# Multiplication written in memory order, and attention products moved ahead of a projection item

## What was changed

The multiplication of a dilated tile walks its 512 elements in the order of its output, so that it writes one after another and reads both inputs with a stride. And the flag that puts a slot's products ahead of its projection item, which stood only behind a slot with a turn (a transposed differential tile), is also set behind each slot that has a rotation for units 5 to 7.

```diff
-        self.after_turn = False
+        self.values_first = False
...
-                mine[j + 1].after_turn = True
+                mine[j + 1].values_first = True
+        for a, s in zip(mine, mine[1:]):
+            if a.rot is not None and a.rot.u > 4:
+
+                s.values_first = True
...
-            if s.after_turn:
+            if s.values_first:
                 for b in s.avs:
                     pe_values(e, b)
             if s.begin is not None:
...
-            if not s.after_turn:
+            if not s.values_first:
                 for b in s.avs:
                     pe_values(e, b)
...
     def dve_tile_mul(e, tile):
         e.wait_ge(act_nr, tile.k + 1)
-        e.tensor_tensor(out=mixB[:, tile.u, tile.t * 512:(tile.t + 1) * 512].rearrange("p (i r) -> p r i", r=16),
-                        in0=xy[:, 0, :].rearrange("p (r i) -> p r i", r=16),
-                        in1=xy[:, 1, :].rearrange("p (r i) -> p r i", r=16), op=ALU.mult).then_inc(dve_mul, 1)
+        e.tensor_tensor(out=mixB[:, tile.u, tile.t * 512:(tile.t + 1) * 512].rearrange("p (i r) -> p i r", r=16),
+                        in0=xy[:, 0, :].rearrange("p (r i) -> p i r", r=16),
+                        in1=xy[:, 1, :].rearrange("p (r i) -> p i r", r=16), op=ALU.mult).then_inc(dve_mul, 1)
```

## What the kernel has to compute

```python
D_MODEL = 1024; BATCH = 16; SEQ = 2048
DIL_CONFIGS = ((128, 1), (512, 4), (2048, 16))

def diff_attention(q, k, v, lam):          # 4 heads, causal, 128 value columns
    ...
    p = jax.nn.softmax(jnp.where(mask, s, -jnp.inf), axis=-1)
    attn = p[:, :, 0] - lam * p[:, :, 1]
    return jnp.einsum('bhqk,bkhe->bqhe', attn.astype(v.dtype), v)

def dilated_attention(q, k, v):            # 8 heads, three (window, dilation) branches
    ...
    wts = jax.nn.softmax(jnp.stack(lses, axis=0), axis=0)
    out = jnp.sum(wts[..., None] * jnp.stack(outs, axis=0), axis=0)

# the layer: q and k of both kinds are turned by rope_partial after the projection
x = x + jnp.concatenate([a_out, b_out], axis=-1) @ w_out[l]
```

## The kernel as it stood

| what | value |
|---|---|
| median of 3 runs | 3055.13 us |
| the profiled execution's own time / its span | 3056.77 / 3055.2 us |
| spans of the 8 cores | 3043.4 to 3055.2 us |
| PE (TensorE) busy | 2818.4 us (92%) |
| DVE (VectorE) busy | 1477.9 us (48%) |
| ACT (ScalarE) busy | 1169.6 us (38%) |
| POOL (GpSimd) busy | 511.5 us (17%) |
| chain that ended last | PE 76%, DVE 9%, issue 7%, ACT 5%, DMA 2% |
| PE busy of 60 us, 620 to 680 us (dilated stage) | 48.92 us, DVE 48.50 us |
| PE busy of 60 us, 860 to 920 us (differential stage) | 48.26 us, DVE 31.43 us |

### Profiler output for the unedited kernel

One profiled execution on the slowest core, in us unless ns is written; L12 is line 12 of the kernel. 1 busy time (PEld: TensorE's weight loads), 2 busy tenths in 40 slices (PEclk: granted clock), 3 DMA queues, 4 the chain that ended last, 5 costly groups with the idle time before them and its releaser, 6 DMA issues.

```text
span 3055.2 us, 53459 instructions; the slowest of 8 cores (3043.4 to 3055.2 us)
## 1 busy us (share of the span) xinstructions
PE 2818.4 (92%) x17908; PEld 1396.0 (46%) x18192; DVE 1477.9 (48%) x2225; ACT 1169.6 (38%) x1868; POOL 511.5 (17%) x576
## 2 busy tenths in 40 slices
PE   5999999888888899999999999988888889999998
PEld 2444444444445444444444444444444554444444
DVE  3354326687555633413354523267775556234225
ACT  4211016566666630110371110267666675101114
POOL 0010010454333000001000100025443320010010
PEclk9999999999999999999999999999999999999999
DMA  6242030110003121323365422101000031131132
GB/s 163 42 70 35 8 56 11 22 15 16 13 14 64 22 49 18 52 42 49 69 180 151 70 42 40 27 11 16 15 15 12 12 63 22 28 55 32 18 56 111
DMA packets 62611, 138.05 MB, mean 45 GB/s; under 512 B 7952, under 2 KB 8080, under 8 KB 62352
## 3 DMA queue, kind: packets, MB, share of 16 engines
q0 software_dynamic: 47232, 86.00, 17.6%
q1 hardware_dynamic: 15120, 48.60, 4.7%
HBM read 203.79 MB, written 16.78 MB: 72 GB/s over the span
## 4 chain that ended last, share of the span: by engine, by line
PE 76%; DVE 9%; issue 7%; ACT 5%; DMA 2%; POOL 1%; DVEq 0%; ACTq 0%; another core or an unknown queue 0%; SPq 0%; POOLq 0%
PE pall L642 19%; PE pall L650 19%; PE pall L665 17%; PE pall L718 6%; PE pall L881 3%; PE pall L832 3%; ACT U L1100 3%; PE pall L723 2%; DVE U L1324 2%; PE pall L760 2%; DVE U L1345 1%; PE pall L847 1%; PE pall L624 1%; PE pall L775 1%; DVE x_sb L1209 1%
## 5 line engine op out<-in xcount | busy, mean ns | idle before, releaser
L1054 ACT ACTIVATE U<-pall 128x512 f32<-128x512 f32 x352 | 210.2, 597 | 1374.8 <-PE pall L642 1369.1
L1218 DVE TENSOR_TENSOR U<-U,pall 128x512 bf16<-128x512 f32 x352 | 242.1, 688 | 902.6 <-PE pall L650 883.2
L642 PE MATMUL pall<-hT,U 128*128 128x512 bf16 x2762 | 664.5, 381 | 11.4 <-DVE hT L1197 5.9
L650 PE MATMUL pall<-hT,U 128*128 128x512 bf16 x2756 | 663.8, 381 | 7.3 <-DVE U L1218 2.8
L665 PE MATMUL pall<-U 128*128 128x512 bf16 x2753 | 611.8, 379 | 3.5 <-DVE x_sb L1209 0.2
L1100 ACT ACTIVATE U<-pall 128x1024 bf16<-128x1024 f32 (+1 forms) x472 | 430.8, 935 | 158.0 <-PE pall L760 114.1
L1209 DVE SCALAR_TENSOR_TENSOR x_sb<-pall,x_sb 128x512 f32<-128x512 f32 x512 | 351.7, 691 | 205.9 <-PE pall L665 187.7
L650 PEld LDWEIGHTS pall<-hT,U 128*128 128x128 bf16 x2816 | 276.3, 98 | 340.5 <-issue 11.5
L642 PEld LDWEIGHTS pall<-hT,U 128*128 128x128 bf16 x2816 | 275.5, 98 | 341.5 <-issue 15.9
L665 PEld LDWEIGHTS pall<-U 128*128 128x128 bf16 x2816 | 273.9, 98 | 323.4 <-issue 0.9
L718 PE MATMUL pall<-hT,U 128*128 128x512 bf16 x1207 | 302.6, 389 | 33.0 <-DVE U L1324 20.3
(11 more groups left out here) (96 smaller groups left out, 2068.0 us busy)
## 6 DMA issues: line engine op xcount, KB each, us to landing
U<-ffn_gate POOLq DMA_DIRECT2D x88, 256.0 KB, 6.4
U<-ffn_up POOLq DMA_DIRECT2D x88, 256.0 KB, 7.1
U<-ffn_down POOLq DMA_DIRECT2D x88, 256.0 KB, 7.3
x_sb<-x SPq DMA_DIRECT2D x32, 512.0 KB, 15.9
y<-U SPq DMA_DIRECT2D x32, 512.0 KB, 3.5
U<-w_in POOLq DMA_DIRECT2D x48, 256.0 KB, 3.7
U<-x SPq DMA_DIRECT2D x16, 512.0 KB, 4.7
U<-w_out POOLq DMA_DIRECT2D x16, 256.0 KB, 8.9
```

Of the source, the lines that this page charges most:

```text
L642: ins = e.matmul(pb[k], lhsT=wg_r[:, c % NWG, dc, :], rhs=hT[:, dc, ts], start=dc == 0, stop=dc == 7)
L650: ins = e.matmul(pb[2 + k], lhsT=wu_r[:, c % NWG, dc, :], rhs=hT[:, dc, ts], start=dc == 0, stop=dc == 7)
L1054: e.activation(out=sg[:, k, :], in_=pb[k], func=AF.Silu).then_inc(act_silu, 1)
L1218: e.tensor_tensor(out=aT[:, c % 8, tq * 512:(tq + 1) * 512], in0=sg[:, k, :], in1=pb[2 + k], op=ALU.mult).then_inc(dve_aT, 1)
```

## Timing with the edit

The edit saved 1.1% of the run time.

The kernel takes 3022.69 us after the change against 3055.13 us before (medians); the ratio is 0.9891 with a 95% interval of 0.9874 to 0.9908, so 28 to 38 us are gone.

What follows compares the result with a forecast made beforehand. TensorE sets the pace of both stages, but in the dilated stage often waits for VectorE's program order. 24 us for multiplications plus 9 for the order make 33 us off 3055: 3022 us expected, between 3000 and 3042.

Steps and rivals of the forecast that it cites:

- about 690 ns for the multiplication: VectorE's dilated-stage multiplication with only its inputs strided: about 690 ns instead of 2548, roughly 1.8 us less, 32 times.
- The term of 24 us for the multiplications: Dilated stages: 0.75 us less TensorE waiting for each multiplication, 12 us a sequence, 24 us in all.
- only what TensorE waited for comes off the end: Of some 55 us of VectorE's time saved in the dilated stages, only TensorE's waits shorten the kernel.
- The term of 9 us for the order: Differential units 4 to 6: products fill the item's wait for the sine in 18 slots, about 0.5 us each, 9 us.
- The way to the other side: Two strided reads cost as much as the strided write, and the later item delays the next unit's first scores: 3068 us.

## Review

### Why the prediction was right: the time and the side, by two terms that missed in opposite ways

**What bounds it.** Forecast: TensorE sets the pace and waits for VectorE's program order in the dilated stage. This held. The main cause of the measured outcome, 3055.13 to 3022.69 us (ratio 0.9891, interval 0.9874 to 0.9908), is that VectorE is held for 1.14 us in place of 2.34 by each of the 32 multiplications, so that masks, sines and sums behind them reach TensorE sooner. With the multiplication's order of elements changed alone the kernel gained 31 us (ratio 0.9897); of the 35.7 us that the four attention stages lose in all (mean of eight cores) this part gives 29.3. With the fast multiplication done twice, which holds VectorE about as long as the slow one, 24.2 us of it came back, out of the 29.9 us by which the stages differ between the slow and the fast multiplication, the products being moved in both.

**The step "about 690 ns for the multiplication" failed.** It measured 1142 ns (median). It was borrowed from the sum of numerators and denominators, 683 ns, which was said to read one input at a stride. That reading of the kernel was wrong: the sum's inputs come in runs of at least 32 elements. In a kernel with four forms of the multiplication it took 684 ns with both inputs in a row, 1032 with one at 128-byte steps and 1141 with both. The Trainium skill, page "Advanced Engine Details and Errata", section "SBUF Cachelines", says that accesses which each fall into another 16-byte line pay a penalty. By that, 128-byte steps should cost, and the trace agrees with 1032 and 1141 ns. The sum's runs of 128 bytes have no such steps, and its 683 ns are free of the penalty.

**The term of 24 us for the multiplications (0.75 us each) was too small, and its premise, that only what TensorE waited for comes off the end, failed.** It measured 29 to 30 us, 0.92 each, though VectorE saved 1.2 us a time and not 1.8. The dilated stages alone gave 23.8 us, close to the 24, but by luck: what the premise left out was TensorE's clock. In the dilated stages of one core idle time fell by only 14.9 us and the busy time of the same matmuls by 10.0, as the granted clock rose from 0.98 to 1.00 and 0.99. In one place of the timeline, at and after waits of 1.07, 0.37 and 0.75 us within 4 us, the clock averaged 0.57 over 8 us; with 0.38 and 0.75 us left it stayed at 1.00. The other 5.5 us came in the differential stages, where two of a sequence's 16 multiplications fall and which the sum had left out.

**The term of 9 us for the order was too large in what reached the end.** Its mechanism was right to the count: in 18 slots the item's wait fell from 0.80 to 0.24 us, and TensorE's waits for the sine fell from 25.1 to 14.8 us. But with the order changed alone the kernel gained 7 us (ratio 0.9976, interval 0.9958 to 0.9995), and its stages 5.8: idle time in the differential stages fell by 9.1 us and TensorE's busy time there rose by 1.1 and 3.4 us. The clock took back nearly all of this difference in one place. The seventh projection item of each unit has no products to put ahead of it and still waits 1.6 to 1.8 us; behind that wait its eight matmuls ran mostly at half clock, about 3.3 us in place of 1.89, in 35 of 48 cases with the products moved alone and in 31 of 48 with both changes, against 10 of 48 before and 7 of 48 with the multiplication changed alone. So this goes with the moved products; why the clock falls there more often with them is open, as no run held the clock fixed. Of the 11.5 us by which both changes shorten the differential stages, about half is not the order's at all: the multiplication's 5.5 us.

**The way to the other side** was that strided reads cost as much as the strided write, ending at 3068 us. Strided reads do cost, but 1142 ns against 2344. The later item cost little beside the clock: idle time in the differential stages fell by 9.1 us, where the 18 shortened waits make 10.1.

**The sum.** 24 + 9 = 33 us was forecast; the measured parts are about 30 and 6, and the median moved 32.4. The total was met by luck, since the two misses nearly cancel. Had the multiplication really taken 690 ns, the gain would hardly have been greater: cut to an eighth of its columns, 0.22 us each, it shortened the dilated stages by 6.3 us more in all.

### What to carry to other kernels

Read the stride of the write first: on VectorE a two-byte result written at 32-byte steps was the dearest form here, and moving the stride to the reads halved the instruction; take a price for strided reads from an instruction with the same operands, and look in the kernel how many elements it reads in a row before calling it strided: the sum's runs of 32 cost nothing. Count a removed wait in two parts, the wait itself and the matmuls behind it that run at half clock. The second part can come or not from place to place, and it can have the other sign: here the clock fell more often behind a wait that had not changed. Shortening an instruction on a second engine pays only while something queues behind it: the first 1.2 us a time bought 24 us of dilated stage, the next 0.9 only 6.

### What the runs showed of the hardware

- VectorE, 512 columns, f32 inputs in SBUF, bf16 output: 684 ns with all in a row; 1032 ns with one input at 128-byte steps; 1141 ns with both; 2344 ns with reads in a row and the output written at 32-byte steps. With both inputs at 64-byte steps the lowest time was 1017 ns.
- VectorE, a sum of 512 f32 columns, one input in PSUM and the other in SBUF in runs of 32 elements: 683 ns, no more than all in a row.
- Around and after waits of 1.07, 0.37 and 0.75 us within 4 us, 8 us passed at a mean granted clock of 0.57; with 0.38 and 0.75 us alone, 8 us at 1.00.
- Behind one and the same wait of 1.6 to 1.8 us the clock was at half in 10 and 7 of 48 cases where the waits of the item ahead were 0.80 us, and in 35 and 31 of 48 where products had cut them to 0.24 us, and in 38, 33 and 31 of 48 in the three other kernels with the products moved (one profiled execution each).
- At full clock the matmuls of a dilated stage are busy for 181.5 us; at a mean clock of 0.98 the same matmuls took 187.2.
